# Three up chunks interleaved at the entry of the FFN, with the weights of four chunks prepared in dead regions

### Which function is being tuned?

```
mix = concat(pool, short conv, spatial gate) @ w_out
x   = x + rmsnorm(mix) * g_mix_post
a   = (rmsnorm(x) * g_ffn_pre) @ ffn_up          # gate and value columns
h   = gelu(causal_conv(gate) + bias) * value
x   = x + rmsnorm(h @ ffn_down) * g_ffn_post
```

### What does the change do?

Three up chunks now go side by side, k-tile by k-tile, in `tb[0]`, `tb[1]` and `tb[2]`; the fourth follows in `tb[3]`. Split weights for the last two output chunks are written where `a_hi` and `a_lo` lie (not in use at that time), those of the third and fourth up chunk where `m_hi` and `m_lo` lie, once the last output chunk has been made. The first and second up chunk are split during the last output chunks. The part of the token sums that reads `acc` is issued inside the last output chunk. The splits of later chunks are moved from the gate steps of the first two pairs to places before them, the second norm's sums go to position 13 of the fourth chunk and its spread into the fifth. The loads of six up chunks are issued by their own loop, and the stores of the states are issued within it.

```diff
@@ -184,6 +184,12 @@
     wx_lo = sb("wx_lo", [P, 4 * 512], F32R, where="xT", plus=8192)
+    out_w = [(sb(f"out_hi{e}", [P, KD * P], F32R, where=where),
+              sb(f"out_lo{e}", [P, KD * P], F32R, where=where, plus=CHUNK_B))
+             for e, where in enumerate(("a_hi", "a_lo"))]
+    up_w = [(sb(f"up_hi{e}", [P, KD * P], F32R, where=where),
+             sb(f"up_lo{e}", [P, KD * P], F32R, where=where, plus=CHUNK_B))
+            for e, where in enumerate(("m_hi", "m_lo"))]
     ffn_out = sb("ffn_out", [P, 7, P], where="m_hi", plus=NG * HW * 4)
@@ -414,20 +420,30 @@
                     load(C_OUT // 2 + i, e, wcols(wout_v, 2 * i + e))
-            sp.wait_ge(states_done, 1)
-            n_stored = 0
...
-            def load_group(g, n_pairs):
-                with sp.Fori(0, NG) as i:
+            def store_states():
+                sp.wait_ge(states_done, 1)
...
+            n_stored = NPOOL + 3
+            for c in range(6):
+                sp.wait_ge(w_lo_done, 2 * (C_FFN - 4 + c) + 2)
+                sp.wait_ge(w_hi_done, 2 * (C_FFN - 2 + c) + 1)
+                off = ((C_FFN + c) % 4) * KD * P
+                sp.dma_start(raw[:, off:off + KD * P].rearrange("p (k c) -> p k c", c=P),
+                             wcols(up, (c % 2) * NF + c // 2)).then_inc(landed[c % 2], 16)
+                if c == 3:
+                    store_states()
+
+            def load_group(g, n_pairs, i0=0):
+                with sp.Fori(i0, NG) as i:
                     q = C_FFN // 2 + g * (PER_GROUP // 2) + i
@@ -438,7 +454,8 @@
                         load(q, e, rows[:, :, bass.ds((2 * i + e) * P, P)], NG)
-            with sp.Fori(0, GROUPS - 1) as g:
+            load_group(0, KD // 2, 3)
+            with sp.Fori(1, GROUPS - 1) as g:
                 load_group(g, KD // 2)
@@ -472,20 +489,21 @@
         def _(pe):
-            def passes(out, e, k, hi, lo, start, stop, ready_hi=None, ready_lo=None):
-
-                s = slice((e * KD + k) * P, (e * KD + k + 1) * P)
+            def passes(out, e, k, hi, lo, start, stop, ready_hi=None, ready_lo=None, w=None):
+
+                s = slice((e * KD + k) * P, (e * KD + k + 1) * P) if w is None else slice(k * P, (k + 1) * P)
+                whi, wlo = w or (w_hi, w_lo)
                 hi = h_tile(k, 0, T) if hi is h_hi else tile(hi, k)
                 if ready_hi:
                     pe.wait_ge(*ready_hi)
-                pe.matmul(out, w_hi[:, s], hi, start=start, stop=False)
-                pe.matmul(out, w_lo[:, s], hi, start=False, stop=False)
+                pe.matmul(out, whi[:, s], hi, start=start, stop=False)
+                pe.matmul(out, wlo[:, s], hi, start=False, stop=False)
                 if ready_lo:
                     pe.wait_ge(*ready_lo)
-                return pe.matmul(out, w_hi[:, s], tile(lo, k), start=False, stop=stop)
+                return pe.matmul(out, whi[:, s], tile(lo, k), start=False, stop=stop)
             def chunk(q, e, hi, lo, order, ready_hi=None, ready_lo=None, beside=None, bank=None,
-                      hurry=False):
+                      hurry=False, w=None):
                 pe.wait_ge(w_lo_done, 4 * q + 2 * e + 2 - hurry)
@@ -498,7 +516,7 @@
                     last = passes(out, e, k, hi, lo, n == 0, n == len(order) - 1,
-                                  ready_hi and ready_hi(n), ready_lo and ready_lo(n))
+                                  ready_hi and ready_hi(n), ready_lo and ready_lo(n), w)
                 last.then_inc(used, 1)
@@ -516,14 +534,27 @@
                 bank = mm[1] if n == 4 else tb[5]
-                parts = [acc, sq] if n in (2, 4) else [acc]
-                if n in (2, 4):
-                    pe.wait_ge(squared, KD if n == 2 else 2 * KD + WIDE)
+                parts = [acc, sq] if n == 4 else [acc]
+                if n == 4:
+                    pe.wait_ge(squared, 2 * KD + WIDE)
                 for i, (t0, nt) in enumerate(tiles):
...
                 last.then_inc(total, 1)
+
+            def out_sums(part):
+
+                if part is acc:
+                    pe.wait_ge(summed, SUMMED[2])
+                    pe.wait_ge(r_done, 2)
+                else:
+                    pe.wait_ge(squared, KD)
+                for i, t0 in enumerate((0, P, T - P)):
+                    last = pe.matmul(tb[5][:, i:i + 1], part[:, t0:t0 + P], ones[:, 0:1],
+                                     start=(part is acc and i == 0), stop=(part is sq and i == 2))
+                if part is sq:
+                    last.then_inc(total, 1)
             def spread_r(n):
@@ -660,9 +691,11 @@
             chunk(C_OUT // 2, 1, m_hi, m_lo, READY)
-            with pe.Fori(C_OUT // 2 + 1, C_FFN // 2) as q:
+            with pe.Fori(C_OUT // 2 + 1, C_FFN // 2 - 1) as q:
                 pair(q, m_hi, m_lo, READY)
-            token_sums(2)
+            chunk(C_FFN // 2 - 1, 0, m_hi, m_lo, READY, w=out_w[0])
+            chunk(C_FFN // 2 - 1, 1, m_hi, m_lo, READY, beside={12: [lambda: out_sums(acc)]}, w=out_w[1])
+            out_sums(sq)
             spread_r(2)
@@ -682,24 +715,22 @@
-            q0, LAG = C_FFN // 2, 6
+            q0 = C_FFN // 2
             pe.wait_ge(states_done, 1)
-            for n in range(KD + LAG):
-                for e, k in ((0, n), (1, n - LAG)):
-                    if not 0 <= k < KD:
-                        continue
-                    if k == 0:
-                        pe.wait_ge(w_lo_done, 4 * q0 + 2 * e + 2)
-                    last = passes(tb[e][:, 0:T], e, k, a_hi, a_lo, k == 0, k == KD - 1,
-                                  *((a_hi_done, KD + k + 1), (a_lo_done, KD + k + 1)) if e == 0 else ())
+            for k in range(KD):
+                for j in range(3):
+                    if k in (0, KD // 2):
+                        pe.wait_ge(w_lo_done, 4 * q0 + 2 * j + 1 + k // (KD // 2))
+                    last = passes(tb[j][:, 0:T], j, k, a_hi, a_lo, k == 0, k == KD - 1,
+                                  *((a_hi_done, KD + k + 1), (a_lo_done, KD + k + 1)) if j == 0 else (None, None),
+                                  up_w[0] if j == 2 else None)
                     if k == KD - 1:
                         last.then_inc(used, 1)
-            chunk(q0 + 1, 0, a_hi, a_lo, order, beside={9: [lambda: token_sums(3)]}, bank=tb[2],
-                  hurry=True)
-            chunk(q0 + 1, 1, a_hi, a_lo, order, beside={1: [lambda: spread_r(3)]}, bank=tb[3])
+            chunk(q0 + 1, 1, a_hi, a_lo, order, beside={13: [lambda: token_sums(3)]}, bank=tb[3], w=up_w[1])
             for e in range(2):
                 pe.wait_ge(drained[e], q0)
-                chunk(q0 + 2, e, a_hi, a_lo, order, bank=mm[e])
+                chunk(q0 + 2, e, a_hi, a_lo, order, beside={3: [lambda: spread_r(3)]} if e == 0 else None,
+                      bank=mm[e], hurry=(e == 0))
             up_pairs(0, EARLY + 1)
@@ -810,6 +841,14 @@
             act.preload_act_table(ACT.Sqrt)
+            def split_half(c, h, dst, base=0):
+
+                off = (c % 4) * KD * P + h * (KD * P // 2)
+                d = base + h * (KD * P // 2)
+                act.wait_ge(landed[c % 2], 16 * (c // 2) + 16)
+                act.activation(dst[:, d:d + KD * P // 2], raw[:, off:off + KD * P // 2],
+                               ACT.Copy).then_inc(w_hi_done, 1)
+
             def split_hi(q, e, blocks=KD):
@@ -934,26 +973,39 @@
                                    ACT.Copy).then_inc(states_done, 1)
-            with act.Fori(1, KD // 2 - 1) as i:
+            with act.Fori(1, KD // 2 - 2) as i:
                 for e in range(2):
                     take_out(C_OUT + 2 * i + e, 2 * i + e, e)
                     split_hi(C_OUT // 2 + i + 1, e)
+            for e in range(2):
+                take_out(C_FFN - 4 + e, KD - 4 + e, e)
+                for h in range(2):
+                    split_half(C_FFN - 2 + e, h, out_w[e][0])
+            for h in range(2):
+                split_half(C_FFN, h, w_hi)
             take_out(C_FFN - 2, KD - 2, 0)
-            split_hi(C_FFN // 2, 0)
-            take_out(C_FFN - 1, KD - 1, 1)
+            for h in range(2):
+                split_half(C_FFN + 1, h, w_hi, KD * P)
+            act.wait_ge(used, C_FFN)
+            act.wait_ge(summed, SUMMED[2])
+            act.activation(sq[:, :], mm[1][:, 0:T], ACT.Square).then_inc(squared, 1)
+            split_half(C_FFN + 2, 0, up_w[0][0])
             root(2)
-            split_hi(C_FFN // 2, 1)
+            act.activation(tile(f, KD - 1), mm[1][:, 0:T], ACT.Copy,
+                           scale=col(V_MIX_POST + KD - 1)).then_inc(drained[1], 1)
+            split_half(C_FFN + 2, 1, up_w[0][0])
             for k in range(KD):
...
                 act.activation(tile(f, k), tile(xT, k), ACT.Square).then_inc(squared, 1)
-            for e in range(2):
-                split_hi(C_FFN // 2 + 1, e)
+                if k in (10, 13):
+                    split_half(C_FFN + 3, (k - 10) // 3, up_w[1][0])
```

(54 more changed lines are left out.)

### What does the profiler show before the change?

How to read it: one execution, slowest core, us unless ns; L and a number is a source line. 1 busy time by engine, 2 the same in 40 slices (tenths; PEclk the granted TensorE clock), 3 DMA queues, 4 the chain that set the end, 5 groups by cost and what they waited for, 6 DMA issues and landing times.

```text
span 1366.1 us, 24821 instructions
## 1 busy us (share of the span) xinstructions
PE 1335.0 (98%) x9003; PEld 1319.6 (97%) x9003; DVE 762.2 (56%) x1170; ACT 504.9 (37%) x730; POOL 116.4 (9%) x225
## 2 busy tenths in 40 slices
PE   6999999999989999999999999999999999999997
PEld 5999999999978999999999999999999999999995
DVE  6447755553358655544555654455555445656445
ACT  4333422334345333333333333333333333333653
POOL 4542000000025000000000000000000000000001
PEclk9999999999989999999999999999999999999999
DMA  8555355555543555456555545655544565554453
GB/s 232 160 143 154 99 154 154 151 133 149 157 124 95 152 154 145 117 148 181 147 154 152 145 124 150 169 150 154 154 126 134 148 175 154 154 149 129 118 155 100
DMA packets 379007, 199.55 MB, mean 146 GB/s; under 512 B 3924, under 2 KB 374592, under 8 KB 378968
## 3 DMA queue, kind: packets, MB, share of 16 engines
q1 hardware_dynamic: 378896, 198.83, 53.0%
q0 software_dynamic: 80, 0.31, 0.1%
HBM read 195.68 MB, written 3.56 MB: 146 GB/s over the span
## 4 chain that ended last, share of the span: by engine, by line
PE 94%; DVE 2%; SPq 2%; POOL 1%; DMA 0%; issue 0%; ACT 0%; DVEq 0%; ACTq 0%
PE mm L481 30%; PE mm L485 30%; PE mm L482 30%; POOL xT L1652 1%; SPq L341 1%; PE tb L732 1%; DVE y_tok L1536 1%; DMA sgu_bias<-in_sgu_b_dram 0%; DVE sq L1375 0%; DVE w_lo L1102 0%; PE tb L524 0%; SPq L355 0%; PE tb L481 0%; PE tb L482 0%; PE tb L485 0%
## 5 line engine op out<-in xcount | busy, mean ns | idle before, releaser
L481 PE MATMUL mm<-a_hi,w_hi 128*128 128x320 f32 x1888 | 586.9, 311 | 0.0
L485 PE MATMUL mm<-a_lo,w_hi 128*128 128x320 f32 x1888 | 584.2, 309 | 1.8 <-DVE a_lo L1151 1.8
L482 PE MATMUL mm<-a_hi,w_lo 128*128 128x320 f32 x1888 | 583.7, 309 | 0.0
L824 ACT ACTIVATE w_hi<-raw 128x1024 fp32r (+3 forms) x396 | 364.9, 970 | 448.8 <-PE mm L485 435.5
L1102 DVE TENSOR_TENSOR w_lo<-raw,w_hi 128x1024 fp32r<-128x1024 f32 (+1 forms) x396 | 434.7, 1139 | 130.7 <-ACT w_hi L824 130.6
L485 PEld LDWEIGHTS mm<-a_lo,w_hi 128*128 128x128 f32 x1888 | 354.6, 188 | 2.7 <-DVE a_lo L1151 2.5
L481 PEld LDWEIGHTS mm<-a_hi,w_hi 128*128 128x128 f32 x1888 | 354.8, 188 | 1.2
L482 PEld LDWEIGHTS mm<-a_hi,w_lo 128*128 128x128 f32 x1888 | 354.9, 188 | 0.3
L485 PE MATMUL mm<-m_lo,w_hi 128*128 128x320 f32 x916 | 283.1, 309 | 0.0
L481 PE MATMUL mm<-h_hi,w_hi 128*128 128x320 f32 x660 | 205.7, 312 | 0.0
L482 PE MATMUL mm<-h_hi,w_lo 128*128 128x320 f32 x660 | 203.9, 309 | 0.0
(11 more groups left out here) (241 smaller groups left out, 833.9 us busy)
## 6 DMA issues: line engine op xcount, KB each, us to landing
raw<-in_ffn_up_dram SPq DMA_DIRECT2D x88, 1024.0 KB, 5.7
raw<-in_ffn_down_dram SPq DMA_DIRECT2D x60, 704.0 KB, 4.8
raw<-in_w_in_dram SPq DMA_DIRECT2D x34, 1024.0 KB, 5.6
raw<-in_w_out_dram SPq DMA_DIRECT2D x16, 1024.0 KB, 6.0
x_tok<-in_x_prompt_dram SPq DMA_DIRECT2D x4, 512.0 KB, 7.5
raw<-in_ffn_down_dram SPq DMA_DIRECT2D x2, 1024.0 KB, 5.6
out_dram<-y_tok SPq DMA_DIRECT2D x8, 256.0 KB
raw<-in_ffn_down_dram SPq DMA_DIRECT2D x1, 768.0 KB, 4.3
```

Of the source, the lines that this page charges most:

```text
L481: pe.matmul(out, w_hi[:, s], hi, start=start, stop=False)
L482: pe.matmul(out, w_lo[:, s], hi, start=False, stop=False)
L485: return pe.matmul(out, w_hi[:, s], tile(lo, k), start=False, stop=stop)
L824: act.activation(w_hi[:, d:d + half], src, ACT.Copy).then_inc(w_hi_done, 1)
```

### How long did it take before?

| | before |
|---|---|
| median of 3 runs | 1370.25 us |
| the profiled execution | 1367.87 us, span 1366.1 us |
| TensorE busy | 1335.0 us (98%) |
| VectorE busy | 762.2 us (56%) |
| ScalarE busy | 504.9 us (37%) |
| GpSimd busy | 116.4 us (9%) |
| chain that ended last | PE 94%, DVE 2%, SPq 2%, POOL 1% |

### What was expected?

TensorE was taken to bound the kernel except at the FFN entry, where it waits for VectorE's tiles. The seventh chunk's start at 451.5 instead of 455.2 us gains about 3.7 us: 1366.5 us, range 1362.5 to 1369.8.

### Did it help?

Change in run time: -0.38%.

The changed kernel takes 1364.26 us, the median of 5 runs (1363.73 to 1365.34); the kernel before took 1371.25 us on the same chip (5 runs, 1367.58 to 1371.69). The ratio is 0.9962, with a 95% interval of 0.9952 to 0.9973: 5.2 us less at the ratio, 7.0 us between the medians. The profiled execution took 1364.26 us.

A forecast was written before the change was run, and what follows sets the result against it.

The forecast's parts named there:

- TensorE's lead half lost again to VectorE: FFN entry: TensorE waits some 4 us for the seventh chunk's weights, giving back half of what it won.
- TensorE would be fed from the first tile on by three chunks: FFN entry: tiles come 1.08 us apart, three chunks consume one in 1.31; the fourth chunk ends about 8 us earlier.
- The start of the stream would gain 0.8 us: Ahead of the first tile: halving the 2.35 us weight split before the scaling gives about 0.8 us; moved sums gain little.
- The low clock would cost the three chunks some 2.7 us: First three up chunks: 21 us plus some 2.7 us for half rate to about 408, ending near 425.6.
- VectorE would come to its first gate step 2 us later: VectorE at the entry: first gate step near 437 instead of 434.93, after two more chunks' splits.
- The net gain of the entry would be 3.7 us: Seventh chunk's start: 455.2 - 451.5, about 3.7 us net, after TensorE's wait for its weights.
- Slower, through a split or a load that comes late ahead of the factor: Entry: stream held 3 to 4 us, seventh chunk's wait 8 us, 1372 us; slower by over 0.3% has chance 0.09.

### Why the forecast time held, and which of its steps did not

The forecast was 1366.5 us, 3.7 us under the time before, with TensorE's lead half lost again to VectorE. The changed kernel took 1364.26 us, and the ratio of 0.9962 is 5.2 us. The cause is in two parts of about the same size.

One is the entry. Both kernels can be laid on a mark ahead of it, the start of VectorE's addition to `acc` for the last output chunk but one. From this mark to the end the changed kernel took 977.0 and 977.1 us in its two traces. With the old entry it was 978.4 and 978.5 us in two traces, and 979.9 to 980.0 us in four where TensorE's clock fell at a wait of 2.1 us. So the entry gives 1.4 to 2.9 us.

The other is not at the entry at all: the change writes one more pair of output chunks out of TensorE's hardware loop. This alone, done to the kernel before, gives a ratio of 0.9973 (0.9961 to 0.9985), 3.7 us; done together with the same on ScalarE and VectorE it gives 0.9983 (0.9974 to 0.9992), 2.3 us; on ScalarE and VectorE without TensorE it gives 0.9996. It acts in the first 60 us. There TensorE made 273 to 294 passes in the four traces with its loop as before, and 297 to 306 in six of the seven with the pair written out (280 in the seventh); from 60 to 380 us all eleven are alike, 2183 passes without a wait. The two parts add up to between 3.7 and 6.6 us, and the 5.2 us lie in between. Which part is the larger the runs do not settle, and why the second works stays open.

- TensorE would be fed from the first tile on by three chunks: right. It made 70 passes from 405 to 415 us, 45 before; the fourth chunk ended 7.7 us earlier from the mark (7.4 in the second trace of each kernel), and 8 had been forecast.
- The start of the stream would gain 0.8 us, from the halved split ahead of the scaling: right. The first up pass came 0.9 us earlier from the mark (399.43 - 385.49 = 13.9 us, before 402.56 - 387.74 = 14.8) and 0.6 us earlier in the second traces, and the sums moved into the last output chunk gained nothing: from the mark to the factor's first step 8.60 us, before 8.66.
- The low clock would cost the three chunks some 2.7 us: right within a microsecond. Their 144 passes took 22.8 us in one trace and 23.8 us in the other, where 144 x 0.145 us is 20.9 us, so 1.9 and 2.9 us.
- VectorE would come to its first gate step 2 us later and so make TensorE wait some 4 us for the seventh chunk: right. The gate step came 2.3 us later from the mark (49.5 us, before 47.2), and the wait was 3.9 us in both traces. With that one split moved ahead the kernel took 1359.37 us, 4.9 us less.
- The net gain of the entry would be 3.7 us, the distance by which the seventh chunk starts earlier: this step failed, by a term left out. The seventh chunk did start 3.2 us earlier from the mark, but the wait ahead of it let the clock fall from 2.4 to 1.2 GHz, and 11 passes fewer in 450 to 455 us cost 1.6 us. A wait was priced by its length, and it costs its length and what the clock takes behind it. The Trainium skill's page "TensorE: Matmul & The Clock Gate", Part 1, says that throttled is the default state and activity releases it, and that where the change of clock falls differs from run to run, because the window that is looked at does not start with the kernel. The traces agree: behind a wait of 2.1 us the clock fell in four of six, behind one of 3.8 to 3.9 us in all four traces that have it.
- Forecast nowhere: that 2.3 to 3.7 us would come from the first 60 us. The forecast looked only at the rows of the stretch where the diff acts on the order of work, not at the length of the programs.
- Slower, through a split or a load that comes late ahead of the factor: did not occur. The one load that was late held ScalarE for 0.2 us.

That the time came out near the forecast was in part luck: the entry gained less than forecast, and the start gained something that was not forecast. The interleave was needed even so: with the third chunk behind the first two again, and all else as changed, the kernel took 1370.3 us, a ratio of 1.0001. The second norm's sums came 5.5 us later, a split waited for its buffer, and the seventh chunk's split began 5.5 us later. The lead of TensorE was worth something because VectorE's next inputs hang on it.

### What carries over to other kernels?

When a stage is made quicker on the busiest engine, list the next things that its helpers must deliver, in their program order, and move a delivery that is needed soon ahead of one that is needed late; here one split, one gate step earlier, was worth 4.9 us, about as much as the rest of the change. Lay two traces on a common mark in unchanged code before reading a gain of a few microseconds, and when the timed gain is larger than the stretch behind the mark shows, test the parts of the diff that only alter how a program is laid out, such as a loop iteration written out. Take more than one trace of each kernel for this, for the same code reached the mark up to 3.0 us apart.

### What did the runs show of the hardware?

- Writing one loop iteration of TensorE out, with the same instructions in the same order, shortened a 1370 us kernel by 0.27%, and by 0.17% with ScalarE and VectorE done too. The DMA issues of another engine near 7 us took 0.59 and 0.54 us instead of 0.82 and 0.91 us. On ScalarE and VectorE alone it moved nothing (0.9996, 0.9987 to 1.0005).
- After a wait of 3.9 us TensorE's passes ran at full rate for 1 us, then at half (0.27 us apart instead of 0.15) for some 3 us, in two traces. In the repeat of the changed kernel, and behind the wait of 3.8 us with the third chunk put back behind the first two, the half rate held from the first pass on. Behind waits of 2.1 us, ended by six one-column matmuls, the clock fell in four traces of six and cost 1.5 us.
- The same weight split on VectorE (a half chunk, 128x1024 f32) took 1.22 us with GpSimd idle and 1.90 us while GpSimd worked on 128x320 tiles; two in a row took 3.72 us beside GpSimd and 2.35 us without it.
